# The product of gated attention sums and reciprocals, walked in its inputs' order with a scattered bfloat16 output

**Trace summary.** One profiled execution on the slowest core, in us unless ns is written; L12 is line 12 of the kernel. 1 busy time (PEld: TensorE's weight loads), 2 busy tenths in 40 slices (PEclk: granted clock), 3 DMA queues, 4 the chain that ended last, 5 costly groups with the idle time before them and its releaser, 6 DMA issues.

```text
span 1165.5 us, 21238 instructions; the slowest of 8 cores (1148.9 to 1165.5 us)
## 1 busy us (share of the span) xinstructions
PE 999.0 (86%) x6480; PEld 494.8 (42%) x6480; DVE 869.2 (75%) x1360; ACT 638.8 (55%) x1020; POOL 178.3 (15%) x236
## 2 busy tenths in 40 slices
PE   4788968998699889898998877777758999999995
PEld 1333423444355555454554434434423444444442
DVE  0387948995787887878878536878856999999973
ACT  2425523333355454455444659999956666666552
POOL 2000000021000000000000000000001555555554
PEclk8989989998899999999989987989969999999998
DMA  9978996897633444344442395967474777777653
GB/s 139 210 141 163 179 208 120 211 188 172 133 109 102 134 158 125 96 115 126 145 137 92 84 297 200 230 187 204 86 192 95 172 181 178 166 184 177 146 163 109
DMA packets 119774, 182.22 MB, mean 156 GB/s; under 512 B 51952, under 2 KB 88816, under 8 KB 115696
## 3 DMA queue, kind: packets, MB, share of 16 engines
q1 hardware_dynamic: 111088, 136.43, 39.6%
q0 software_dynamic: 8576, 44.44, 23.8%
HBM read 153.69 MB, written 61.08 MB: 184 GB/s over the span
## 4 chain that ended last, share of the span: by engine, by line
PE 38%; DVE 30%; DMA 11%; issue 11%; ACT 6%; SPq 1%; DVEq 1%; POOL 1%; POOLq 0%; ACTq 0%
PE ps L1736 10%; PE ps L1769 9%; PE ps L964 4%; PE ps L1484 4%; PE ps L1453 3%; DMA u_d<-sb_ust 3%; DMA sb_cst<-cst 3%; DVE sb_R L1171 2%; DVE sb_tt L1157 2%; PE ps L1748 2%; ACT sb_E L1427 2%; PE ps L1759 2%; DVE sb_ust L442 2%; DVE sb_MM L1120 2%; DVE sb_m L418 2%
## 5 line engine op out<-in xcount | busy, mean ns | idle before, releaser
L407 PE MATMUL ps<-sb_x,sb_wu 128*128 128x512 bf16 x480 | 113.2, 396 | 19.1 <-DVE sb_ust L442 15.3
L1769 PE MATMUL ps<-sb_wgate,sb_h1T 128*128 128x512 bf16 x512 | 115.7, 379 | 4.4 <-ACT sb_sg L1711 4.4
L1427 ACT ACTIVATE sb_E<-ps 128x1024 bf16<-128x1024 f32 (+5 forms) x144 | 107.6, 810 | 4.5 <-PE ps L1453 4.3
L1514 DVE TENSOR_TENSOR sb_E<-sb_E,sb_x 128x1024 bf16<-128x1024 bf16 (+3 forms) x128 | 71.3, 592 | 38.1 <-ACT sb_E L1427 37.6
L1453 PE MATMUL ps<-sb_Qb,sb_Kb 64*128 64x256 bf16 (+3 forms) x544 | 52.6, 267 | 39.1 <-ACT sb_E L1427 35.4
L1663 POOL TENSOR_TENSOR sb_et<-sb_et,sb_h 128x1024 f32<-128x1024 f32 x32 | 75.4, 2356 | 63.3 <-DVE sb_h L1799 57.1
L1484 PE MATMUL ps<-sb_E,sb_Vb 128*64 128x256 bf16 (+4 forms) x1088 | 81.6, 270 | 2.3 <-issue 0.9
L407 PEld LDWEIGHTS ps<-sb_x,sb_wu 128*128 128x128 bf16 x480 | 48.3, 101 | 82.8 <-issue 31.9
L1769 PEld LDWEIGHTS ps<-sb_wgate,sb_h1T 128*128 128x128 bf16 x512 | 49.9, 98 | 65.3 <-issue 5.4
L1706 ACT ACTIVATE sb_h1b<-sb_h 128x1024 bf16<-128x1024 f32 x32 | 33.8, 1057 | 79.5 <-DVE sb_h L1799 79.5
L1736 PE MATMUL ps<-sb_wout,sb_mixn 128*128 128x512 bf16 x256 | 67.9, 389 | 9.2 <-DVE sb_h L1795 4.8
(11 more groups left out here) (201 smaller groups left out, 2027.1 us busy)
## 6 DMA issues: line engine op xcount, KB each, us to landing
sb_xo<-xo SPq DMA_DIRECT2D x32, 512.0 KB, 5.5
out<-sb_et SPq DMA_DIRECT2D x32, 512.0 KB, 5.7
sb_x<-xs POOLq DMA_DIRECT2D x15, 1024.0 KB, 12.9
sb_x<-xn POOLq DMA_DIRECT2D x9, 1024.0 KB, 12.1
u_d<-sb_ust SPq DMA_DIRECT2D x128, 64.0 KB, 8.5
sb_Ub<-u_d SPq DMA_DIRECT2D x32, 256.0 KB, 4.0
v_d<-sb_Vs SPq DMA_DIRECT2D x9, 768.0 KB, 6.0
sb_Vb<-v_d SPq DMA_DIRECT2D x9, 768.0 KB, 6.2
```

Source lines behind the costliest of these rows:

```text
L407: ins = q.matmul(B.pair(k)[:, (ct % 2) * 512:(ct % 2) * 512 + 512], lhsT=w[:, kt, ct * 128:(ct + 1) * 128], rhs=x[:, kt, :], start=(kt == ...
L1427: B.emptied(k, q.activation(out=E[n % NE][:, 0:2 * m].rearrange("p (h m) -> p h m", h=2), in_=B.pair(k).rearrange("p (h m) -> p h m", h=2) ...
L1514: q.tensor_tensor(out=ev, in0=ev, in1=tv, op=ALU.mult).then_inc(s_prob, 1)
L1769: ins = q.matmul(B.pair(k)[:, 512 * h:512 * h + 512], lhsT=h1T[t % 2][:, kt, :], rhs=X.wgate[:, kt, 512 * h:512 * h + 512], start=(kt == 0 ...
```

**Timings so far.**

| | before |
|---|---|
| device time, median of 3 runs | 1173.74 us (1172.33, 1173.74, 1199.09) |
| profiled execution, its own time / its span | 1167.09 us / 1165.5 us |
| TensorE busy | 999.0 us (86%) |
| VectorE busy | 869.2 us (75%) |
| ScalarE busy | 638.8 us (55%) |
| GpSimd busy | 178.3 us (15%) |
| scaling, L1536 | 35.1 us in 36 instructions |

**Reference program.**

```python
    scores = jnp.where(col_in[:, None, :], scores, jnp.finfo(f32).min)
    probs = jax.nn.softmax(scores, axis=(-2, -1))
    out = jnp.einsum('bhrqik,brikhd->brqhd', probs.astype(v.dtype), v_blk)
    ...
        y_n = neighborhood_attention_2d(q, k, v, na_rpb[i]) * jax.nn.silu(z_n)
        mix = jnp.concatenate([y_s, y_n], axis=-1) @ w_out[i]
        h = h + rms_norm(mix, norm_post[i])
```

**Change tried.** The loop order of the product goes from (j, c, r) to (c, r, j). The inputs `nz` and `rd` are then read one after another, where they were read 8 elements (32 bytes) apart. The output `mixn` was written in runs of `nr` (8, or 4 in the first and last row block) adjacent bfloat16 elements; now neighbouring writes lie 512 elements (1,024 bytes) apart, and the same places hold the same values at the end. Waits, buffers and the number of instructions are unchanged.

```diff
@@ def scaled(m) @@
                 e.wait_ge(s_nz, m + 1)
                 e.wait_ge(s_ln, 2 * m + 2)
                 q.tensor_tensor(
-                    out=X.mixn[:, hp, :].rearrange("p (j c r) -> p j c r", j=8, c=8)[:, :, :, r0:r0 + nr],
-                    in0=nz[m % 2][:, 0:64 * nr].rearrange("p (c r j) -> p j c r", c=8, r=nr),
-                    in1=rd[m % 2][:, 0:64 * nr].rearrange("p (c r j) -> p j c r", c=8, r=nr), op=ALU.mult).then_inc(s_mix, 1)
+                    out=X.mixn[:, hp, :].rearrange("p (j c r) -> p c r j", j=8, c=8)[:, :, r0:r0 + nr, :],
+                    in0=nz[m % 2][:, 0:64 * nr].rearrange("p (c r j) -> p c r j", c=8, r=nr),
+                    in1=rd[m % 2][:, 0:64 * nr].rearrange("p (c r j) -> p c r j", c=8, r=nr), op=ALU.mult).then_inc(s_mix, 1)
```

**Effect.** The edit cost 3.0% of the run time.

The changed kernel takes 1207.16 us (median of 5 runs, 1205.48 to 1209.6) against 1172.33 us before: a ratio of 1.0301, 95% interval [1.0279, 1.0323], about 35 us slower. The prediction was 1172 us, between 1166 and 1180 us.

A forecast was written before the change was run, and what follows sets the result against it. The prediction took ScalarE, not VectorE, to bound the kernel around the change. Logarithm waits of 1.7 us and some 0.3 us at the last scaling allowed at most 2 us, likeliest 1.5: 1173.7 - 1.5 = 1172.2 us, between 1166 and 1180 us.

The forecast's parts named there:

- What bounds the stage: Steady attention stage: ScalarE full, 29.34 and 29.45 of 30 us; VectorE 25.61 and 25.64, some 0.65 us idle per group.
- The price of the scattered write: Scaling's bfloat16 output, neighbours 1024 bytes apart: from no extra cost, saving 15.5 us of VectorE work, to strided-read cost, saving nothing.
- The rival that the prediction held strongest: Scaling: each scattered two-byte write slow, large product about 2.5 us, 21 us more, end at 1195 us; chance 0.05.
- second step: Each attention group: of 1.4 us more scaling, VectorE's 0.65 us of idle absorbs its part; the rest times 28 gives 21 us.
- Who waits: ScalarE's logarithm waits for the scaling 3 times, 1.7 us together; with 0.3 us at the last scaling, at most 2 us gain.

**Why the prediction was wrong.**

**The main cause.** The scaling's scattered bfloat16 writes made it 2430 ns long instead of 1080 ns, and a closed chain of waits put 1.28 of these extra 1.35 us into every group's time. The scaling of one group releases the reciprocal buffer to ScalarE's logarithm; the reciprocal and an exponential follow on ScalarE; VectorE's next product, gating and scaling wait for that exponential. This circle went from 4.36 us, an estimate (the 3.27 us of all its other steps plus 1.09 us of scaling), just inside ScalarE's pace of 4.44 us per group, to a measured 5.72 us. From the first scaling to the last it adds 35.7 us, and the kernel went from 1172.33 to 1207.16 us. With the writes put back into runs of eight and the reads kept in order (the values then land in other places), the product took 682 ns and the kernel 1167.03 us.

**What bounds the stage: right, for the kernel before.** The prediction read ScalarE as full (29.4 of 30 us) and VectorE as not. A shorter scaling indeed brought almost nothing (0.997 [0.9939, 1.0] with in-order reads and unscattered writes), a gain of 0 to 7 us where 1.5 us was forecast.

**The price of the scattered write: wrong, and the step that failed.** In its main case the prediction let it range from nothing to what the strided reads cost, so the product between 600 and 1080 ns. It measured 2430 ns. The prediction took the read's behaviour for the write's. The reads are float32; the written elements are half as wide. Added products in an otherwise unchanged kernel gave 1.08 us for float32 written 32 bytes apart, as for float32 reads 32 bytes apart, but 2.43 us for bfloat16 written singly 16 bytes apart. Writing 1024 bytes apart cost no more. The old order had runs of eight, and its 1080 ns were all reads: with reads in order and the same runs it was 682 ns.

The Trainium skill, "SBUF — State Buffer", section "Door 1: The DMA port swizzle", speaks of 16-byte lines and a penalty for each access that goes to a new one. The trace agrees on the 16 bytes (2.43 us there and no more beyond). It puts the free stride of bfloat16 at eight elements; the measurement differs and decides: single writes eight elements apart took 2.43 us, and four elements (8 bytes) apart, two to such a line, already 1.28 us against 0.68 us.

**The rival that the prediction held strongest: right in the write, wrong in the slack.** The prediction named single two-byte writes as slow and 2.5 us for the product, but gave that a chance of 0.05, and reckoned that 0.65 us of each group vanishes in VectorE's idle time: 1195 us. Next to nothing vanished: the product became 1.35 us longer and the group 1.28 us. This second step failed too; with the room as reckoned the time would still have been 1195 us and outside the range. VectorE's idle time was 0.60 us per group before and 0.64 us after, with the scaling 1.35 us longer: it was a wait for an exponential inside the circle, not room. With a third reciprocal buffer the changed kernel's idle time did become room: VectorE 30.00 of 30 us busy, 4.99 us per group instead of 5.73, 1184.28 us. The same buffer in the kernel before moved nothing (0.9989 [0.9954, 1.0024]). With a second, unscattered product in front of each scaling, the kernel before ran at 5.36 us per group, as the circle's sum gives (1.00 us of delay by the added product, 1.09 us of scaling, 3.27 us for the rest); so the duration counts, whatever causes it. That kernel's time, 1.0147 [1.0093, 1.0201] times the one before, rose by less than the 26 us of its pace, and why stays open, though its profiled execution was 26.4 us longer.

**Who waits.** In the kernel before, ScalarE's logarithm waited for the scaling only 3 times, for 1.7 us together, and the prediction used this to cap what a faster scaling can give. That holds downwards. It says nothing of a slower scaling: the three waits stood at the end of the stage, and in the steady groups, without any wait, the logarithm started only 0.12 us after the scaling that it depends on had ended (792.93 against 792.81 us). That distance was the room there was. With the scaling 1.35 us longer the logarithm waited 30 times, for 29.7 us.

**What to carry to other kernels.**

When a product must reorder its data, let the far steps fall on the side with the wider elements, and keep at least two adjacent bfloat16 elements in each write: here that is the difference between 0.68 and 2.43 us. Before calling an engine's idle time slack, add up the chain that leads from the instruction back to itself through the buffers it frees: if that sum is near the period, the slack is not there, and one more buffer is what makes it real. And where a change can make an instruction longer, few waits for it are no proof of room: look at how long after its end the instruction that depends on it starts. Here it was 0.12 us.

**What was not expected of the hardware.**

Runs of two bfloat16 elements, 256 of them 1024 bytes apart, cost nothing over contiguous writes (0.68 us both), while 512 single ones cost 3.6 times as much. VectorE reading 256 bytes apart and writing singly 16 bytes apart at once takes 2.45 us, no more than the write alone. And the probability products behind the scattered product only seem to lengthen: three are recorded with 1.98 us instead of 1.76 us in the steady stage, but the first of them starts 0.40 us before the scattered product ends (805.32 against 803.28 + 2.44 us), where it started 0.10 us before the end of the old one (792.71 against 791.72 + 1.09 us). Counted from that end the three take 1.58 us, against 1.66 us before.
